# Reordering the pairs, the banks and the S5 block steps of the input projection

### What is the reference?

```python
hn = rms_norm(h, norm_g)                       # 1024 tokens x 1024
proj = hn @ w_in
rg_x, rg_gate, gq, gk, gv, gz, gb, ga, s5_u, s5_gate = split_columns(proj)
xr = causal_dwconv(rg_x, rg_conv_w, rg_conv_b)
y_rg = rg_lru(xr, ...) * silu(rg_gate)         # two gates (sigmoid), a scan over time
q, k, v = silu(causal_dwconv([gq, gk, gv], conv_w))
q, k = l2_normalize(q) * 128 ** -0.5, l2_normalize(k)
y_s5 = s5_ssm(s5_u, ...)                       # a complex diagonal state space, 32 groups
```

### What does the change do?

The order of the pairs is new (the two `s5g` pairs earlier, q, k, v in triples, z at the end). P4 goes to the bank of P7 instead of that of P6, so it waits for U3 instead of U2; the gate products of the RG-LRU go to the bank of P6, and stand around P4 at the end of a pair. The S5 blocks start at slot 8 instead of 7. VectorE does a block's frame between W and the gate step of an even slot and its tables behind U3 of the same slot, and the states in an odd slot. TensorE turns the tables after P2 of the same pair, takes the inputs after P5 of the next, and the outputs one slot earlier counted from the block's start. The GpSimd work of a block is spread over two pairs, and ScalarE's steps for a block stand at the ends of the slots.

```diff
-    pairs = [("u", 0), ("u", 1), ("rgx", 0), ("rgg", 0), ("s5g", 0), ("q", 0), ("k", 0), ("rgx", 1), ("rgg", 1), ("s5g", 1),
-             ("v", 0), ("q", 1), ("k", 1), ("v", 1), ("q", 2), ("k", 2)]
-    pairs += [("z", g) for g in range(Z_HERE // 2)] + [("v", 2), ("q", 3), ("k", 3), ("v", 3)]
+    pairs = ([("u", 0), ("u", 1), ("rgx", 0), ("rgg", 0), ("rgx", 1), ("s5g", 0), ("s5g", 1), ("q", 0), ("k", 0), ("rgg", 1), ("v", 0)]
+             + [(x, g) for g in range(1, 4) for x in ("q", "k", "v")] + [("z", g) for g in range(Z_HERE // 2)])
...
+    conv_at[slot_of["rgx", 2]], conv_at[slot_of["rgx", 3]] = 12, 14
...
-    S5_0, S5_P = 7, 4
+    S5_0, S5_P = 8, 4
...
-    rg_pair = {p: k for k, p in enumerate((3, 4, 5, 6, 8, 9, 10, 12))}
+    rg_pair = {p: k for k, p in enumerate((3, 4, 5, 6, 9, 10, 11, 12))}
...
-        bank = {"P1": C.ps[0], "P2": C.ps[0], "P5": C.ps[1], "P3": C.ps[1], "P6": C.ps[2], "P4": C.ps[2], "P7": C.ps[3], "RG": C.ps[3]}
+        bank = {"P1": C.ps[0], "P2": C.ps[0], "P5": C.ps[1], "P3": C.ps[1], "P6": C.ps[2], "P7": C.ps[3], "P4": C.ps[3]}
...
 # GpSimd: rows of the states
-                b = at_s5(2 * pr, 3)
-                queue = iter(()) if b is None else state_rows(b)
-                next(queue, None)
+                b = at_s5(2 * pr, 0)
+                if b is not None:
+                    queue = state_rows(b)
+                if queue is not None and pr % 2:
+                    next(queue, None)
...
-                next(queue, None)
+                if queue is not None and pr % 2 == 0:
+                    next(queue, None)
...
 # TensorE: waits of the products
                 elif x == "P4":
-                    eng.wait_ge(s_add, ad(p, "U2"))
+                    eng.wait_ge(s_add, ad(p, "U3"))
...
-                        eng.wait_ge(s_add, ad(p - 1, ("C12", "C21", "U3")[i]))
+                        eng.wait_ge(s_add, ad(p - 1, ("C12", "U2", "C21")[i]))
...
-                    if x == "P7" and p - 1 in rg_pair:
+                    if x == "P6" and p - 1 in rg_pair:
                         eng.wait_ge(s_sig, 2 * rg_pair[p - 1] + 2)
...
 # TensorE: order
             def middle(n):
                 if n == 10:
                     gate_cols()
-                b = at_s5(n, 5)
-                if b is not None:
-                    outputs(b)
-                if n - 3 in lidx:
-                    norm(n - 3, 0)
-
-            def ending(n):
-                if n - 3 in lidx:
-                    norm(n - 3, 1)
                 b = at_s5(n, 1)
                 if b is not None:
                     turn_tables(b)
...
                     turn_kernel(b)
                     inputs(b)
+                b = at_s5(n, 4)
+                if b is not None:
+                    outputs(b)
+                if n - 3 in lidx:
+                    norm(n - 3, 0)
+
+            def ending(n):
+                if n - 3 in lidx:
+                    norm(n - 3, 1)
 
             for pr in range(1, NPR):
                 product(pr, "P1")
-                if pr - 1 in rg_pair:
-                    rg_product(pr - 1, 1)
                 product(pr, "P5")
                 middle(2 * pr)
                 product(pr, "P6")
...
                 product(pr, "P2")
                 middle(2 * pr + 1)
                 product(pr, "P3")
-                product(pr, "P4")
                 if pr in rg_pair:
                     rg_product(pr, 0)
+                product(pr, "P4")
                 ending(2 * pr + 1)
-            for n in range(NS, NS + 2):
-                middle(n)
-                ending(n)
+                if pr in rg_pair:
+                    rg_product(pr, 1)
...
 # ScalarE: order in a slot
                 if not odd and pr - 1 in rg_pair:
-                    rg_sig(rg_pair[pr - 1], 0)
+                    rg_sig(rg_pair[pr - 1], 1)
+                    rg_exp(rg_pair[pr - 1])
...
-                b = at_s5(n, 5)
-                if b is not None:
-                    y_out(b)
-                b = at_s5(n, 2)
-                if b is not None:
-                    copies(b)
                 if n - 3 in lidx:
                     log_half(n - 3, 0)
+                if odd and pr in rg_pair:
+                    rg_sig(rg_pair[pr], 0)
...
 # VectorE: order in a slot
+                b = at_s5(n, 0)
                 if not odd and inside:
                     add(pr, "U2")
                     add(pr, "W")
+                    if b is not None:
+                        frame(b)
                     if n in rg_one:
                         rg_one_(rg_one[n])
                     if (n, 1) in conv_in:
                         conv(conv_in[n, 1])
                     add(pr, "C22")
                     add(pr, "U3")
-                elif not odd and (n, 1) in conv_in:
-                    conv(conv_in[n, 1])
+                    if b is not None:
+                        tables(b)
...
                 b = at_s5(n, 3)
                 if b is not None:
                     states(b)
                 if odd and inside:
                     add(pr, "C21")
-                b = at_s5(n, 0)
-                if b is not None:
-                    frame(b)
-                    tables(b)
```

More of the change, by code:

```diff
@@ L507, in _ @@
                     eng.dma_start(S.d["gcol"], cols[:, :, :].rearrange("p q r -> p (q r)")).then_inc(s_gd, 16)
-                b = at_s5(n, 6)
+                b = at_s5(n, 5)
                 if b is not None:
@@ L556, in state_rows @@
                 yield
+            queue = None
             for pr in range(1, NPR):
@@ L652, in rg_product @@
                     eng.wait_ge(s_cv, cidx[slot_of["rgx", t]] + 1)
-                    eng.wait_ge(s_add, ad(p, "U3"))
+                    eng.wait_ge(s_add, ad(p, "U2"))
                 else:
                     eng.wait_ge(s_sig, 2 * k + 1)
-                eng.matmul(bank["RG"][:, :], wr[:, j, t, :], xr[:, t % 2, half_(half)], start=True, stop=True).then_inc(s_rgm, 1)
+                eng.matmul(bank["P6"][:, :], wr[:, j, t, :], xr[:, t % 2, half_(half)], start=True, stop=True).then_inc(s_rgm, 1)
             def gate_products():
@@ L750, in middle @@
                     gate_cols()
-                b = at_s5(n, 5)
+                b = at_s5(n, 1)
+                if b is not None:
+                    turn_tables(b)
+                b = at_s5(n, 2)
+                if b is not None:
+                    turn_kernel(b)
+                    inputs(b)
+                b = at_s5(n, 4)
                 if b is not None:
@@ L759, in ending @@
                     norm(n - 3, 1)
-                b = at_s5(n, 1)
-                if b is not None:
-                    turn_tables(b)
-                b = at_s5(n, 2)
-                if b is not None:
-                    turn_kernel(b)
-                    inputs(b)
             for pr in range(1, NPR):
                 product(pr, "P1")
-                if pr - 1 in rg_pair:
-                    rg_product(pr - 1, 1)
                 product(pr, "P5")
@@ L848, in rg_sig @@
                 eng.wait_ge(s_rgm, 2 * k + j + 1)
-                eng.activation(gates[:, j, :], bank["RG"][:, :], ACT.Sigmoid, bias=bias[:, j, t:t + 1]).then_inc(s_sig, 1)
+                eng.activation(gates[:, j, :], bank["P6"][:, :], ACT.Sigmoid, bias=bias[:, j, t:t + 1]).then_inc(s_sig, 1)
             def rg_exp(k):
@@ L955, in _ @@
                     copy_product(pr, "P1")
-                    if pr - 1 in rg_pair:
-                        rg_sig(rg_pair[pr - 1], 1)
-                        rg_exp(rg_pair[pr - 1])
                     copy_product(pr, "P5")
-                b = at_s5(n, 5)
-                if b is not None:
-                    y_out(b)
-                b = at_s5(n, 2)
-                if b is not None:
-                    copies(b)
                 if n - 3 in lidx:
                     log_half(n - 3, 0)
+                if odd and pr in rg_pair:
+                    rg_sig(rg_pair[pr], 0)
                 if n - 2 in sidx:
@@ L991, in _ @@
                     gate_cols()
+                b = at_s5(n, 0)
+                if b is not None:
+                    cos_sin(b)
                 b = at_s5(n, 1)
                 if b is not None:
-                    cos_sin(b)
-                b = at_s5(n, 3)
+                    copies(b)
+                b = at_s5(n, 2)
                 if b is not None:
                     kernel_copies(b)
+                b = at_s5(n, 4)
+                if b is not None:
+                    y_out(b)
         @block.vector
@@ L1322, in _ @@
                     add(pr, "U3")
-                elif not odd and (n, 1) in conv_in:
-                    conv(conv_in[n, 1])
+                    if b is not None:
+                        tables(b)
+                elif not odd and n in rg_one:
+                    rg_one_(rg_one[n])
                 b = at_s5(n, 3)
```

### Where does the old version spend its time?

One profiled execution on the slowest core, in us unless ns is written; L12 is line 12 of the kernel. 1 busy time (PEld: TensorE's weight loads), 2 busy tenths in 40 slices (PEclk: granted clock), 3 DMA queues, 4 the chain that ended last, 5 costly groups with the idle time before them and its releaser, 6 DMA issues. The chain is left out here.

```text
span 4499.9 us, 42344 instructions
## 1 busy us (share of the span) xinstructions
PE 3999.3 (89%) x14626; PEld 1935.0 (43%) x14626; DVE 2918.1 (65%) x4559; ACT 1084.6 (24%) x2016; POOL 775.6 (17%) x580
## 2 busy tenths in 40 slices
PE   8988896997899899887939999979899994999996
PEld 3444443694444454446413333334454541333332
DVE  4777766544667417655667877765656566777775
ACT  3453544254010311273121111112210111111111
POOL 1222331200000001293002222210000000222220
PEclk9999998998999999998979999999999997999998
DMA  5211224546527221108148999961011115999995
GB/s 108 63 57 61 69 79 148 165 131 252 146 91 251 80 52 58 57 1 235 29 178 330 330 347 334 330 227 64 15 58 54 49 39 210 339 327 331 333 349 199
DMA packets 495136, 739.94 MB, mean 164 GB/s; under 512 B 131094, under 2 KB 237430, under 8 KB 494968
## 3 DMA queue, kind: packets, MB, share of 16 engines
q1 hardware_dynamic: 471752, 694.28, 44.8%
q0 software_dynamic: 10016, 36.18, 3.0%
q10 hardware_dynamic: 13200, 7.34, 0.6%
HBM read 660.65 MB, written 77.06 MB: 164 GB/s over the span
## 5 line engine op out<-in xcount | busy, mean ns | idle before, releaser
L635 PE MATMUL ps<-hT,pr_w 128*128 128x512 f32 x480 | 225.9, 619 | 22.4 <-DVE pr_raw L1058 18.0
L2961 PE MATMUL ps<-X,moe_hT 128*128 128x512 f32 x512 | 223.7, 595 | 0.0
L2961 PE MATMUL ps<-moe_wd,moe_hT 128*128 128x512 f32 x512 | 222.4, 592 | 0.0
L3066 DVE TENSOR_TENSOR ffn_w12g<-ffn_w12g,ffn_w11g 128x1024 f32<-128x1024 f32 x64 | 78.2, 1222 | 153.7 <-DMA ffn_w11u<-in_moe_w_up 153.7
L635 PEld LDWEIGHTS ps<-hT,pr_w 128*128 128x128 f32 x480 | 93.7, 199 | 142.2 <-issue 142.2
L2961 PEld LDWEIGHTS ps<-X,moe_hT 128*128 128x128 f32 x512 | 96.7, 191 | 115.6 <-issue 115.6
L2697 POOL MEMSET route_wr<- 128x256 f32 x2 | 0.6, 312 | 842.1 <-POOLq L78 842.1
L2961 PEld LDWEIGHTS ps<-moe_wd,moe_hT 128*128 128x128 f32 x512 | 96.0, 190 | 114.8 <-issue 114.8
L2900 POOL TENSOR_TENSOR moe_xg<-moe_xT 128x256 f32<-128x256 f32 x16 | 77.7, 4853 | 387.2 <-ACT moe_xT L3022 387.2
L635 PE MATMUL ps<-pr_T,pr_w 128*128 128x512 f32 x320 | 143.9, 592 | 0.0
L2573 DVE TENSOR_TENSOR X<-X,ps 128x512 f32<-128x512 f32 x192 | 118.2, 681 | 32.0 <-PE ps L2522 30.8
(11 more groups left out here) (849 smaller groups left out, 9422.4 us busy)
## 6 DMA issues: line engine op xcount, KB each, us to landing
moe_wd<-in_moe_w_down SPq DMA_DIRECT2D x32, 2048.0 KB, 17.3
X<-in_moe_w_down SPq DMA_DIRECT2D x32, 2048.0 KB, 18.4
ffn_w12g<-in_moe_w_gate SPq DMA_DIRECT2D x32, 1024.0 KB, 8.4
ffn_w12u<-in_moe_w_up SPq DMA_DIRECT2D x32, 1024.0 KB, 11.9
ffn_w21g<-in_moe_w_gate SPq DMA_DIRECT2D x32, 1024.0 KB, 12.5
ffn_w21u<-in_moe_w_up SPq DMA_DIRECT2D x32, 1024.0 KB, 14.0
ffn_w11g<-in_moe_w_gate SPq DMA_DIRECT2D x60, 512.0 KB, 10.5
ffn_w11u<-in_moe_w_up SPq DMA_DIRECT2D x60, 512.0 KB, 12.1
```

Source lines behind the costliest of these rows:

```text
L635: ins = eng.matmul(bank[x][:, :], left, right, start=(k == 0), stop=(k == KH - 1))
L2961: ins = eng.matmul(C.ps[6 + half][:, :], hT[:, QK * h + k, :], down(q, h)[:, k, half * BANK:(half + 1) * BANK], start=(h == 1 and k == 0), ...
L3066: eng.tensor_tensor(piece(out, m, q, c), piece(a, m, q, c), piece(b, m, q, c), ALU.subtract).then_inc(s_T, 1)
```

### How long did it take before?

| what | value |
|---|---|
| time, median of 3 runs (lowest to highest) | 4510.03 us (4501.83 to 4512.49) |
| the profiled execution | 4501.83 us, span 4499.9 us |
| TensorE, VectorE, ScalarE, GpSimd busy, whole span | 3999.3, 2918.1, 1084.6, 775.6 us |
| products of pair 1 begin | 67.5 us |
| last product of the stage ends | 719.0 us |
| first instruction of the next stage | 745.0 us |
| one step `rg_one_` on VectorE (399.04 to 405.21) | 6.2 us |
| one convolution of a q, k or v tile on VectorE (431.52 to 436.23) | 4.7 us |
| granted TensorE clock in 400 to 440 and 440 to 480 us | 0.87 and 1.00 |

### What happened to the run time?

New time over old: 1.017, so slower.

| | before | changed |
|---|---|---|
| median | 4509.68 us (4501.83 to 4512.49, 4 runs) | 4585.03 us (4582.39 to 4588.34, 4 runs) |
| ratio to before | | 1.017, 95% interval 1.0152 to 1.0187 |
| first product of pair 1 begins | 67.5 us | 68.5 us |
| last product of the stage ends | 719.0 us | 813.3 us |
| first instruction of the next stage | 745.0 us | 820.3 us |

The change makes the kernel 75 us slower, and the next stage starts 75.3 us later. The spans of the two profiled executions differ by 83.2 us (4583.1 against 4499.9); the 7.9 us beyond lie in stages that the change does not touch. What follows the start of the next stage lasts between 3754.9 us and 3771.3 us in the profiled executions of the six kernels of this study, so no more is read into it.

The account below looks back on a forecast made before the run. TensorE was taken as the busy engine of the input-projection stage, losing time to idling and a lowered clock. 92 + 10 - 38 - 17 gave about 47 us slower, shaded to 40: 4550 us, range 4510 to 4585.

Parts of the forecast that it names:

- A new wait for the tables: Input-projection stage: TensorE waits at least 5.8 us per block for VectorE's tables; with convolutions and gate steps, about 92 us.
- The better spread of VectorE's work: Input-projection stage: it should remove most of TensorE's present idle time (about 53 us), say 38 us.
- The clock adds 10 us: TensorE's granted clock drops after long stalls, some 2.9 us per ten-microsecond stall; part already paid, so 10 us added.
- The tail shrinks from 26 to about 9 us: From the stage's last product to the next stage, with z last: a gain worth 17 us.
- The sum, 47, shaded to 40: Whole kernel: 92 + 10 - 38 - 17, about 47 us slower, shaded to 40.
- the prices 5.5 and 6.2: VectorE's chain before TensorE's table turning: 5.5 us for a block's tables, 6.2 for a gate step.
- The strongest way to the other side: Tables nearly in time, some 3 us waited per block; idle, clock and tail gains all count: about 4455 us.

### Why the prediction had the right cause and too small a loss

The change makes the kernel slower because VectorE, working in the order of its program, now makes an S5 block's frame and tables between the end of P6 and the moment at which TensorE, also in order, has to turn them, with only P7 and P2 (6.9 us) between. TensorE stands for 108.3 us in eight blocks, 12 to 18 us each. With the frame and the tables put back into the slot before, and everything else of the change left in, the kernel took 4500.15 us, below the kernel before; with this one part of the change put into the kernel before, it took 4634.49 us. So this part makes the loss: without it there is none, and alone it makes one.

The forecast was 4550 us, within 4510 to 4585; 4585.03 us were measured, just above that range. Two steps failed: the frame was priced as it ran in the kernel before, and the wait that P4's new bank brings was put at nothing. Point by point:

- *A new wait for the tables: at least 5.8 us in each of eight blocks, and a convolution or a gate step on top, 92 us in all.* The mechanism is right, and the term was too small: 108.3 us. The frame was put at 4.1 us, as it ran in the kernel before, and it took 7.55. The same change moves three of GpSimd's operations into the same moment, since both engines are released by the end of P6, and VectorE's and GpSimd's operations then overlap: four of VectorE's last 1.5 to 1.6 us instead of 0.69. With GpSimd's three moved back to the next pair, three of the frame's operations fell by 20.7 us in total, TensorE's wait by 20.3 to 88.0 us, and the time to 4568.43 us. Over eight blocks the frame cost 8 x 3.45 = 28 us more than was counted; the gate step in four blocks (5.2 us instead of 6.2) and the tables in eight (4.5 instead of 5.5) took 12 of it back, which is luck (see the rows below). The diff showed GpSimd's part, and the prediction didn't ask what would then run beside it. The Trainium skill has the rule for this (SBUF — State Buffer, section "Who interferes with whom"): a VectorE instruction with two inputs in SBUF contends with a GpSimd instruction that reads SBUF, and the pair of ports that the two share is an exclusive lock. The traces agree that the two slow each other: 0.69 us alone, about 1.6 beside GpSimd.
- *The better spread of VectorE's work removes 38 us of the old idle time.* Of the 47.6 us of old waits inside the stage 37.0 did go, all 22.4 for VectorE's output sums and 14.6 of the 25.2 for the norm's logarithm. But a term was missing: P4, now in the bank of P7, waits for U3, 9.8 us, and a gate product waits 0.8 us for ScalarE, so that TensorE's idle time beside the new wait fell by 26.4 us and not by 38. In the kernel with the tables early again the waits for the output sums are gone too, and P4 waits 12.8 us; in the kernel before with the late tables alone the 22.4 us stayed, and P4 doesn't wait. So both belong to the rest of the change; whether the spread of VectorE's work, the order of the pairs or the banks removed the old waits was not isolated.
- *The clock adds 10 us.* About right: TensorE's busy time in the stage grew from 603.9 to 615.3 us. It is a balance. The turning, now right behind the waits, was busy for 52.7 us instead of 31.7; in 173.2 to 177.0 us of the trace it ran at a granted clock of 0.50, the 1.2 GHz level, with 0.42 us for a record that takes 0.27 where TensorE hadn't waited. The 480 records of products that had the 22.4 us of old waits before them were busy for 213.8 us instead of 225.9; no wait stands before them now.
- *The tail shrinks from 26 to about 9 us, with z last.* Right: 7.0 us, worth 19.
- *The sum, 47, shaded to 40.* The terms as measured, with 1 us by which the first product comes later, are 108.3 + 10.6 + 11.4 + 1.0 - 37.0 - 19.0 = 75.3. The shading took away 7 us for which no row spoke.

The trace of the kernel before already held a sign of what the frame would meet. Its tables and its gate step, from which the prices 5.5 and 6.2 were read, have one instruction each that ran beside GpSimd, 1.64 us instead of 0.69 and 1.32 us instead of the 0.42 of the changed kernel. VectorE:

```profile
399.04 1.32 DVE L1091 TENSOR_SCALAR X<-X 128x512 f32<-128x512 f32 x1
...
427.67 1.64 DVE L1005 TENSOR_TENSOR pr_Fr<-pr_Fr,pr_ft 128x512 f32<-128x512 f32 x1
```

GpSimd at these moments:

```profile
398.53 1.55 POOL L537 TENSOR_TENSOR pr_QQ<-pr_lr,pr_cB 128x512 f32<-128x512 f32 x1
...
427.39 1.38 POOL L571 TENSOR_TENSOR pr_w<-pr_w,X 128x512 f32<-128x512 f32 x1 [17.66 <-PE ps L635]
```

The strongest way to the other side that the prediction named, tables that are ready nearly in time with some 3 us a block waited, does not occur in the changed kernel. Its 4455 us are 4510 less 38 and 17; eight waits of 3 us would make it about 4479, unless the clock gave as much back, for which no row spoke. The kernel in which TensorE never waits for VectorE's tables took 4500.15 us: it stands idle for 54.0 us in the stage, 21.5 of them for ScalarE's copy of a block's output, 18.9 for the norm and 12.8 for U3.

The new bank of P4 is a small part of the loss, 9.8 us of waiting in the changed kernel. When the turning of the tables was moved behind P4, the kernel took 4524.04 us, and that wait became 47.1 us, behind the same chain of VectorE; TensorE's order alone got back some 60 us without any work on VectorE being moved.

### What carries over to other kernels?

When a producer and its consumer on two in-order engines are moved into the same step, count the whole chain of the producer from the event that releases it to the last instruction that the consumer needs, and set against it only the work that stands in the consumer's queue between the same event and the wait; everything behind the wait does not help, however much it is. Then look at what else the same event releases: durations taken from a trace in which the neighbours ran at other times are too short for VectorE and GpSimd when the change makes both read SBUF at once (here 4.1 us became 7.55). And when old idle time is booked as a gain, count the waits that the same change brings, as a bank that is now read later: here 37.0 us of old waits went and 10.6 us of new ones came, beside the main one.

### What did the runs show of the hardware?

Four VectorE operations of 128x512 float32 with both inputs in SBUF, side by side with four such operations of GpSimd, took 1.59, 1.48, 1.64 and 1.63 us instead of 0.69, and those of GpSimd 1.55, 1.44, 1.59 and 1.59 us. The first three of these took 1.10, 1.11 and 1.27 us in the kernel before, in a stretch in which VectorE stood idle; its timeline of GpSimd shows:

```profile
390.78 1.10 POOL L537 TENSOR_TENSOR pr_QQ<-pr_lr,pr_cA 128x512 f32<-128x512 f32 x1
391.96 1.11 POOL L537 TENSOR_TENSOR pr_qt<-pr_li,pr_cB 128x512 f32<-128x512 f32 x1
393.15 1.27 POOL L537 TENSOR_TENSOR pr_QQ<-pr_QQ,pr_qt 128x512 f32<-128x512 f32 x1
```

Both engines lose, VectorE more than a factor of two. The addition U2, which reads one of its inputs from PSUM, kept its 0.69 us in the changed kernel although a weight sum of GpSimd starts at the same moment (152.99 and 153.00 us in pair 4); its mean over all 20 pairs is 0.688 us.
